# A streaming encoder layer: the opening's loads and first convolution, and the last tile's close, rearranged

**Profiler page.** How to read it: one execution, slowest core, us unless ns; L and a number is a source line. 1 busy time by engine, 2 the same in 40 slices (tenths; PEclk the granted TensorE clock), 3 DMA queues, 4 the chain that set the end, 5 groups by cost and what they waited for, 6 DMA issues and landing times.

```text
span 2560.9 us, 40253 instructions; the slowest of 8 cores (2539.1 to 2560.9 us)
## 1 busy us (share of the span) xinstructions
PE 2467.5 (96%) x12070; PEld 1133.0 (44%) x12070; DVE 1943.1 (76%) x3205; ACT 1141.8 (45%) x1715; POOL 1315.2 (51%) x1006
## 2 busy tenths in 40 slices
PE   5889999999999999999999999999999999999894
PEld 2345444444444444444444444444444444444342
DVE  3777797887979788787969788796978879697301
ACT  1554372635537263543626254462635346262520
POOL 3764284653818265472827447281735629182703
PEclk8999999999999999999999999999999999999886
DMA  9499599744647474564647455464746547364430
GB/s 193 113 189 216 174 221 245 230 172 170 215 148 236 148 226 153 170 210 159 223 155 231 153 176 203 165 214 148 231 152 198 192 153 226 140 222 148 148 117 33
DMA packets 79732, 462.25 MB, mean 181 GB/s; under 512 B 11648, under 2 KB 13952, under 8 KB 32672
## 3 DMA queue, kind: packets, MB, share of 16 engines
q1 hardware_dynamic: 61712, 380.92, 43.0%
q0 software_dynamic: 17808, 78.75, 15.3%
HBM read 448.94 MB, written 55.82 MB: 197 GB/s over the span
## 4 chain that ended last, share of the span: by engine, by line
PE 89%; POOL 4%; DMA 2%; issue 2%; DVE 2%; ACT 1%; DVEq 0%; POOLq 0%; SPq 0%; ACTq 0%
PE bank L449 33%; PE bank L431 33%; PE bank L309 12%; PE bank L395 8%; PE bank L338 1%; DMA sb_wring<-wblk 1%; PE bank L409 1%; DMA sb_vs<-sc 1%; POOL sb_xrt L1267 1%; POOL sb_xrt L1265 1%; POOL sb_ptmp L1206 0%; POOL sb_xrt L1255 0%; POOL sb_xrt L1231 0%; DVE sb_xrt L988 0%; PE bank L352 0%
## 5 line engine op out<-in xcount | busy, mean ns | idle before, releaser
L858 DVE SCALAR_TENSOR_TENSOR bank<-sb_vext,sb_params,bank 128x512 f32<-128x512 f32 x1740 | 1154.3, 750 | 0.0
L449 PE MATMUL bank<-sb_wring,sb_rb 128*128 128x512 bf16 x4064 | 895.3, 383 | 2.5 <-DMA sb_wring<-wblk 2.3
L431 PE MATMUL bank<-sb_hT,sb_wring 128*128 128x512 bf16 x4000 | 880.4, 383 | 0.8 <-ACT sb_rtmp L697 0.8
L449 PEld LDWEIGHTS bank<-sb_wring,sb_rb 128*128 128x128 bf16 x4064 | 399.9, 98 | 488.1 <-issue 43.0
L431 PEld LDWEIGHTS bank<-sb_hT,sb_wring 128*128 128x128 bf16 x4000 | 394.2, 99 | 481.9 <-issue 40.6
L1243 POOL TENSOR_TENSOR sb_stat<-sb_stat,sb_mhalf 128x1 f32<-128x1 f32 (+1 forms) x65 | 35.9, 552 | 756.6 <-DVE sb_stat L1039 756.5
L697 ACT ACTIVATE sb_rtmp<-bank 128x512 f32<-128x512 f32 x513 | 306.2, 597 | 219.3 <-PE bank L431 218.4
L706 ACT ACTIVATE sb_rb<-sb_rtmp 128x512 bf16<-128x512 f32 x512 | 323.5, 632 | 48.2 <-ACT sb_rtmp L697 1.5
L1026 DVE TENSOR_TENSOR sb_xrt<-bank,sb_xrt 128x512 f32<-128x512 f32 x128 | 88.2, 689 | 320.0 <-PE bank L449 319.7
L309 PE MATMUL bank<-sb_xT,sb_wring 128*128 128x512 bf16 x1440 | 323.9, 380 | 0.0
L610 ACT ACTIVATE sb_tmp<-sb_acc 128x512 f32<-128x512 f32 x64 | 38.3, 624 | 563.7 <-DVE sb_acc L863 563.3
(11 more groups left out here) (142 smaller groups left out, 1779.6 us busy)
## 6 DMA issues: line engine op xcount, KB each, us to landing
sb_wring<-wscr SPq DMA_DIRECT2D x305, 1024.0 KB, 5.0
sb_xrt<-xp SPq DMA_DIRECT2D x64, 512.0 KB, 14.1
yp<-sb_xrt POOLq DMA_DIRECT2D x64, 512.0 KB, 5.4
sb_wring<-wblk POOLq DMA_DIRECT2D x21, 1024.0 KB, 19.2
wscr<-sb_wring SPq DMA_DIRECT2D x18, 1024.0 KB, 12.7
sb_xT<-xpt POOLq DMA_DIRECT2D x15, 1024.0 KB, 16.0
sb_xrt<-wblk POOLq DMA_DIRECT2D x4, 1024.0 KB, 19.5
wscr<-sb_xrt SPq DMA_DIRECT2D x3, 1024.0 KB, 14.8
```

The costliest lines, as they stand in the source:

```text
L431: mm = pe.e.matmul(out, w[:, k, i * 128:(i + 1) * 128], HT(t)[:, k, 0:T], start=k == 0, stop=k == 7)
L449: mm = pe.e.matmul(o[0:n, :], rb[:, m, c * 128:(c + 1) * 128], w[:, k, :], start=qd == 0 and k == 0, stop=qd == 3 and k == 7)
L858: dve.e.scalar_tensor_tensor(out=o[:], in0=src, scalar=wk, in1=o[:], op0=ALU.mult, op1=ALU.add).then_inc(s_tap.h, s_tap.tick((t, c, k)))
```

**Timings so far.**

| what | before |
|---|---|
| time, median of 3 runs | 2560.97 us (2548.45 to 2561.39) |
| the profiled execution's time; its span, on core 5 | 2561.93 us; 2560.9 us |
| spans of the cores | 2539.1 to 2543.4 us; cores 4 and 5: 2558.4 and 2560.9 us |
| PE busy, span | 2467.5 us, 96% |
| DVE / ACT / POOL busy | 76% / 45% / 51% |
| granted TensorE clock from 2400 to 2480 us | 0.81 on cores 4 and 5, 1.00 on the other six |
| DMA share 120 to 140, 140 to 160, 160 to 180, 180 to 200, 200 to 240 us | 0.73, 0.95, 0.98, 1.03, 1.02 |
| PE busy from 2500 to 2530 us, and after that | 28.55 us, and 0.00 us |
| PE waits in the last tile for the normalized rows | 8.8 us in three waits |
| mean of one: root on POOL (L1243), ACT row pass (L725), POOL row operations (L1265, L1267) | 552, 1234, 2364, 2431 ns |

**Computes.**

```python
z = x @ w_in + b_in                       # 1024 -> 1536: u | a | g
v = a * sigmoid(g)                        # GLU
u_ext, v_ext = concat(hist_pool, u), concat(hist_conv, v)
mix = concat(pool_mixer(u_ext),           # trailing means over 2/4/8/16 frames minus the frame, group maps
             silu(LN(depthwise_conv31(v_ext))))
h = LN(alpha * x + mix @ w_out + b_out)
y = LN(alpha * h + relu(h @ w_up)**2 @ w_down)   # 1024 -> 4096 -> 1024
# outputs: y, the last 15 rows of u_ext, the last 30 of v_ext; prompt histories are zero
```

**Change tried.** The opening: the sample's history is loaded at the start, one plain load for each of the two states, into a buffer from which GpSimd copies it to its place; the five parameter rows come in one load to one partition and are spread over the 128 partitions by matmuls with a row of ones (`pe_rows`), scaled by ScalarE as they leave PSUM. Chunk 3 of the first convolution leaves PE (taps 0 to 12 on DVE, 13 to 30 on ScalarE and GpSimd). Two blocks of tile 1's input projection run ahead of tile 0's output projection, and the sample's window sums become joint operations over its four groups. The close: the last tile is transposed, and its first three up blocks are multiplied, in halves of 256 frames; the second half of the down projection goes row chunk by row chunk in the last two tiles; the last normalization is done by DVE in half rows, and SyncE stores each half.

```diff
--- before.py
+++ after.py
-K_PE, K_DVE, K_POOL = range(0, 6), range(6, 13), range(13, KC)
+K_DVE, K_POOL = range(0, 13), range(13, KC)
...
+        ts = acc[:, 1, 0:8 * TS].rearrange("p (a n) -> p a n", a=8)
+        rowsrc = xrt[0:1, 0:5, :]
+        onerow = lnq[0:1, 0:128]
...
+        def pe_rows(i):
+            pe.wait_ge(s_set, "onerow")
+            pe.wait_ge(s_row, 0)
+            for h in range(2):
+                o, freed = BK.take(("row", i, h), (s_rw, (i, h)))
+                if freed:
+                    pe.wait_ge(*freed)
+                pe.e.matmul(o[:], onerow, rowsrc[:, i, h * 512:(h + 1) * 512], start=True, stop=True).then_inc(s_sp.h, s_sp.tick((i, h)))
...
+        def pe_up_half(t, j, half, e):
+            w, sl = ring[slot[e]].rearrange("p (a n) -> p a n", a=8), slice(half * 256, half * 256 + 256)
+            wait_block(e)
+            for i in range(4):
+                mc = 4 * j + i
+                o, freed = BK.take(("up", t, mc, half), (s_relu, (t, mc, half)))
+                if freed:
+                    pe.wait_ge(*freed)
+                for k in range(8):
+                    if mc == 0:
+                        pe.wait_ge(s_hTa if k // 2 % 2 == 0 else s_hTd, (t, k, half))
+                    mm = pe.e.matmul(o[:, 0:256], w[:, k, i * 128:(i + 1) * 128], hT[:, k, sl], start=k == 0, stop=k == 7)
+                if half == 0:
+                    mm.then_inc(s_up.h, s_up.tick((t, mc, 0)))
+                else:
+                    mm.then_inc(s_up.h, s_up.tick((t, mc)))
+        def pe_down_rows(t, h, es, c):
+            o, freed = BK.take(("dn", t, h, c), (s_y1, (t, h, c)))
+            if freed:
+                pe.wait_ge(*freed)
+            for qd in range(4):
+                wait_block(es[qd])
+                w = ring[slot[es[qd]]].rearrange("p (a n) -> p a n", a=8)
+                for k in range(8):
+                    mm = pe.e.matmul(o[:], rb[:, qd * 8 + k, c * 128:(c + 1) * 128], w[:, k, :], start=qd + k == 0, stop=qd == 3 and k == 7)
+                mm.then_inc(s_dn.h, s_dn.tick((t, h, qd, c)))
...
         def pe_program():
+            for i in (4, 0, 1, 2):
+                pe_rows(i)
             pe_inproj_first()
             pe_inproj(0, 0, ("f", 0), (2, 3))
             pe_inproj("s", 0, ("f", 0))
+            pe_rows(3)
             pe_inproj(0, 1, ("f", 1))
             pe_inproj("s", 1, ("f", 1))
-            pe_conv_first(1, range(0, 6))
+            pe_conv_first(range(0, 6))
             pe_inproj(0, 2, ("f", 2))
             pe_inproj("s", 2, ("f", 2))
-            pe_conv_first(3, K_PE)
-            pe_conv_first(1, range(6, KC))
+            pe_conv_first(range(6, 22))
             pe_fold()
+            pe_conv_first(range(22, KC))
+            pe_inproj(1, 0, ("f", 0), (0, 1))
             pe_stats(0)
-            pe_inproj(1, 0, ("f", 0))
+            pe_inproj(1, 0, ("f", 0), (2, 3))
+            pe_inproj(1, 1, ("f", 1))
             pe_wout(0, (0, 3), (0, 4), (0,))
             pe_stats("s")
             pe_wout(0, (0, 3), (0, 4), (1, 2, 3))
-            pe_inproj(1, 1, ("f", 1))
             pe_wout("s", (0, 3), (0, 4))
...
+                if i == last:
+                    pe_last_pass()
+                    break
                 pe_wout(i, (i, 3), (i, 4))
-                if nx:
-                    pe_inproj(nx, 1, (i, 1))
-                pe_turn_rows(i, (i, 2) if nx else None)
+                pe_inproj(nx, 1, (i, 1))
+                pe_turn_rows(i, (i, 2))
                 for j in range(8):
                     pe_up(i, j, (i, 5 + j))
-                for h in range(2):
+                for qd in range(4):
+                    pe_down(i, 0, qd, (i, 13 + qd))
+                if nx < last:
                     for qd in range(4):
-                        if nx and h == 1 and qd == 2:
+                        if qd == 2:
                             pe_stats(nx)
-                        pe_down(i, h, qd, (i, 13 + 4 * h + qd))
+                        pe_down(i, 1, qd, (i, 17 + qd))
+                else:
+                    for c in range(4):
+                        if c == 2:
+                            pe_stats(nx)
+                        pe_down_rows(i, 1, [(i, 17 + qd) for qd in range(4)], c)
+        def pe_last_pass():
+            t = last
+            pe_wout(t, (t, 3), (t, 4), (0, 1, 2))
+            for p in range(4):
+                pe_transposes(t, p, 0)
+            pe_wout(t, (t, 3), (t, 4), (3,))
+            pe_up_half(t, 0, 0, (t, 5))
+            pe_up_half(t, 1, 0, (t, 6))
+            for p in range(4):
+                pe_transposes(t, p, 1)
+            pe_up_half(t, 2, 0, (t, 7))
+            for j in range(3):
+                pe_up_half(t, j, 1, (t, 5 + j))
+            for j in range(3, 8):
+                pe_up(t, j, (t, 5 + j))
+            for qd in range(4):
+                pe_down(t, 0, qd, (t, 13 + qd))
+            for c in range(4):
+                pe_down_rows(t, 1, [(t, 17 + qd) for qd in range(4)], c)
...
         def act_row(i, f):
-            act.wait_ge(s_row[i], 0)
-            act.e.activation(out=rows[i][:], in_=rows[i][:], func=AF.Identity, bias=0.0, scale=f).then_inc(s_rw.h, s_rw.tick(i))
+            for h in range(2):
+                act.wait_ge(s_sp, (i, h))
+                act.e.activation(out=rows[i][:, h * 512:(h + 1) * 512], in_=BK.of["row", i, h][:], func=AF.Copy, bias=0.0,
+                                 scale=f).then_inc(s_rw.h, s_rw.tick((i, h)))
...
         def act_program():
-            for b in range(2):
-                for t in (0, "s"):
-                    act_glu(t, 2 * b)
-                    act_glu(t, 2 * b + 1)
+            for i, f in ((4, 1.0 / ALPHA), (0, ALPHA), (1, ALPHA), (2, 1.0)):
+                act_row(i, f)
+            act_glu(0, 0)
+            act_glu(0, 1)
+            act_glu("s", 0)
+            act_glu("s", 1)
+            act_row(3, 1.0)
+            act_glu(0, 2)
+            act_glu(0, 3)
+            act_glu("s", 2)
+            act_glu("s", 3)
...
-            act_row(4, 1.0 / ALPHA)
-            act_row(0, ALPHA)
-            act_row(1, ALPHA)
-            act_prep(0, 0)
-            act_conv_first1()
             for g in range(4):
                 for h in range(2):
                     act_fold(h, g)
+            act_prep(0, 0)
+            act_conv_first1()
             for c in range(1, 4):
                 act_prep(0, c)
-            act_conv_ln(0)
+            act_mean_sq(0)
+            act_glu(1, 0)
+            act_glu(1, 1)
+            act_rstd_conv(0)
+            for c in range(4):
+                act_silu(0, c)
+            act_glu(1, 2)
+            act_glu(1, 3)
             for c in range(4):
                 act_prep("s", c)
-            act_glu(1, 0)
-            act_glu(1, 1)
             act_conv_ln("s")
             for i in tiles:
                 nx = i + 1 if i < last else None
...
+        def act_last_pass():
+            t = last
+            act_nb(t, 0)
+            act_nb(t, 1)
+            act_hT_half(t, 0, 0)
+            act_hT_half(t, 2, 0)
+            act_nb(t, 2)
+            for mc in range(4):
+                act_relu2(t, mc, 0)
+            act_nb(t, 3)
+            for mc in range(4, 8):
+                act_relu2(t, mc, 0)
+            act_hT_half(t, 0, 1)
+            act_hT_half(t, 2, 1)
+            for mc in range(8, 12):
+                act_relu2(t, mc, 0)
+            for mc in range(12):
+                act_relu2(t, mc, 1)
+            for mc in range(12, 32):
+                act_relu2(t, mc)
...
             if k == 0:
                 dve.wait_ge(s_zero, "v")
                 dve.wait_ge(s_v, (0, c))
-                dve.e.tensor_scalar(out=o[:], in0=src, scalar1=wk, scalar2=pcol(P_CB, c), op0=ALU.mult,
+                if c == 3:
+                    dve.wait_ge(s_acc, (0, 0))
+                dve.e.tensor_scalar(out=o[:], in0=src, scalar1=wk, scalar2=pcol(P_CB, c) if c < 3 else 0.0, op0=ALU.mult,
                                     op1=ALU.add).then_inc(s_tap.h, s_tap.tick((0, c, k)))
-            elif c == 3 and k == K_DVE[0]:
-                dve.wait_ge(s_v, (0, c))
-                dve.wait_ge(s_acc, (0, 0))
-                dve.wait_ge(s_cv, 3)
-                dve.e.scalar_tensor_tensor(out=o[:], in0=src, scalar=wk, in1=BK.of["cv", 3][:], op0=ALU.mult,
...
+        def dve_y_last(c):
+            s, x = stat2[c], xrow(last, c)
+            dve.wait_ge(s_rw, (3, 1))
+            dve.wait_ge(s_y1, (last, 1, c))
+            for h in range(2):
+                sl = slice(h * 512, h * 512 + 512)
+                dve.wait_ge(s_bn2, (last, 2, c))
+                dve.e.scalar_tensor_tensor(out=x[:, sl], in0=x[:, sl], scalar=s[:, 12:13], in1=rows[2][:, sl], op0=ALU.subtract,
+                                           op1=ALU.mult).then_inc(s_yd.h, s_yd.tick((c, h, 0)))
+            dve.wait_ge(s_rs2, (last, c))
+            for h in range(2):
```

(212 more changed lines are left out.)

163 lines of the change are left out of this document (88 added, 75 removed).

**Effect.** Run time went down by 1.5%.

The changed kernel took 2515.59 us (median of 4 runs, 2514.65 to 2517.63), the kernel before 2554.71 us in the same session (2547.49 to 2561.39): a ratio of 0.985, 95% interval 0.980 to 0.989.

The account below looks back on a forecast made before the run. TensorE is busy for 96% of the span, so only its waits at both ends can be won: 24 (close) + 4 (normalized rows) + 20 (opening) = 48 us, taking 2561 to about 2512 us, range 2488 to 2533.

Parts of the forecast that it names:

- the close: Behind PE's last matmul: the end, 32 us behind PE, shrinks to some 8 us with chunk-by-chunk down projection; removes 24 us.
- PE's waits for the last tile's normalized rows: Last tile: working in halves should take about 4 of the 8.8 us that PE waits.
- The opening: Start of the kernel: of some 25 us, 20 kept, because busy DMA from 140 to 240 us may give PE new waits.
- The wait for the sample's history: Opening: history issued at 22.18 us holds DVE, ScalarE, then PE for 12.7 us; loaded at the start it should hold nobody.
- The waits around the first normalization: Opening: these waits, 4.3 us and smaller, are partly filled by tile 1's blocks.
- The row matmuls: Opening: the 15.4 us before PE's first operands stay, and take in the row matmuls.
- New waits for weights: Opening: DMA, busy for 0.95 to 1.03 from 140 to 240 us, may give PE new waits; 20 of 25 us kept.
- Cores 4 and 5 ran the last tile at a clock of 0.81: Last tile: these cores ended about 20 us behind the others; if that goes, 2492 us instead of 2512.
- The strongest way to slower: Denser matmuls bring 0.81 for three more tiles on the slowest core, some 35 us each: about 2615 us; slower 0.03.

**Why the prediction came out right in its number, and wrong in one of its reasons.**

The forecast was 2512 us (2488 to 2533), the time 2515.59 us. (2561 us less the 48 us that were added up is 2513.)

What made the slowest core faster is the close, and it was sized well. The last matmul and the end lay 32.3 to 33.5 us apart before and 7.2 us after; 24 us had been forecast. PE's waits for the last tile's normalized rows fell from 8.8 to 2.6 us, where 4 us had been taken off. The changed close with the old opening ran at 2515.56 us against 2545.96 us before: the same time as the whole change. What the opening gains, the slowest core does not keep.

The opening was sized nearly well for a core at full clock: tile 0's first up matmul came 18.8 to 24.5 us earlier on the eight cores, where 20 had been kept of 25; with the changed opening and the old close, cores at full clock ended 16 us earlier. Its parts were not as forecast:
- The wait for the sample's history was undersized. It was priced at PE's own wait of 12.7 us on the slowest core; on the eight cores this wait was 11.8 to 15.7 us. With only these loads moved in the kernel before, the first up matmul came 16 us earlier in the mean of the cores (17.4 on core 3). Part of the rest is the clock: on core 3 twelve float32 matmuls behind the wait took 7.5 us before, with a granted clock of 0.58 from 40 to 60 us, and 5.4 us with the loads moved, at 1.00.
- The waits around the first normalization were to be partly filled by two blocks of tile 1. They were not: on core 3 the waits from the end of the first convolution to the first up matmul sum to 12.9 us before and 13.4 after. The blocks moved ahead, and the wait moved behind them.
- The row matmuls, which spread the parameter rows over the partitions, were to fit into PE's wait for its first operands. Eight of them took 14.0 us, 1.75 us each, and the first block of the input projection began at 18.3 us instead of 14.8 on core 3.
- New waits for weights, for which 5 us had been held back, sum to 1.3 to 6.7 us on a core before and 2.1 to 9.2 us after, in tiles 0 and 1. They went with ends of the cores at full clock that lie up to 10 us apart (2482.6 to 2492.2 us).

The step that failed is the one that carried these 20 us to the end: "Cores 4 and 5 ran the last tile at a clock of 0.81", a lag of 20 us that the sum kept as it was. In the profiled execution of the changed kernel no core was at 0.81 in the last tile. Nor was it a fixed part of the kernel before: in eleven executions of later sessions, at 2543.7 to 2555.1 us, no core had a mean clock below 0.981, where these two had 0.975. The changed kernel has a stretch of its own, in tile 0: two cores of that execution run at 0.81 from about 115 to 280 us, leave tile 0's down projection some 22 us behind a core at full clock, then wait longer for weights in tile 1 (9.2 against 3.6 us), and end 27 us behind (2513.6 against 2486.6 us). Since the slowest core is timed, this takes back what the opening gains. The number came out right by luck: a lag of 20 us stood in the sum, and the lag that was measured stands in another place and comes with the change. The strongest way to slower had named this mechanism (denser matmuls bring 0.81), but for three more tiles at 35 us; it was about one tile and 22 us, 27 with the waits behind it.

What brings it was narrowed down by runs. Three kernels have the whole changed opening: the changed kernel, the same with the old close, and the same with GpSimd's row operations in the close. In each of their eight executions two or more cores ran lower there, by the granted clock of the stretch in the profiled ones and by the cores' mean clocks in the others. With the five rows loaded as before instead of spread by matmuls, none had in two executions: 2495.5 and 2498.2 us. With the old opening plus early history plus row matmuls, none had in four (2535.68 us). So the row matmuls (or the absence of the five loads that they replace) bring it, together with the rest of the changed opening; the first half of this rests on two executions only. What it is about them is open. A busy PE alone is not it: before the clock fell, core 1 of the changed kernel had been busy on PE for 90.5 of the first 100 us, but the six cores of that execution that kept 1.00 had been for 89.2 to 91.0, and all cores of the kernel with the old opening, early history and row matmuls for 89.4 to 91.7. How many cores fall varies too: two in the profiled execution, but in another one cores 0 to 5 had mean clocks of 0.983 to 0.985 beside 0.995 and 0.996 on cores 6 and 7. Why these and not the others is open. The Trainium skill (TensorE: Matmul & The Clock Gate, Part 1) tells of a current limiter that takes a whole die to 13/16 of the full clock and holds it there while the load lasts. The level agrees with the 0.81 here; the rest does not, and the measurement counts: in the profiled execution two cores of a die kept 1.00 beside two at 0.81, and all eight held 1.00 from 480 to 2000 us with PE busy throughout.

**What to carry to other kernels.**

A serial chain of small steps behind the last matmul is won surest by the order of the last products: here finishing one row chunk after the other took 15 us off the end, moving the row work to a faster engine 11 more. A small load that is needed early is worth issuing before the large ones: moving the history loads brought tile 0's up projection forward by 16 us, more than the 12.7 us of PE's own wait on the core that was read. And where the slowest of eight cores is timed, look at the granted clock of every core before and after: in the profiled run some 21 us were won at the start on all eight cores and lost again on two. Idle time that looks free to fill may not be: leaving the row matmuls out made this kernel some 19 us faster.

**What the runs showed of the hardware that was not expected.**

- The stretch at 0.81 stood on two cores of a die at once: 0 and 1 in the changed kernel, 4 and 5 with the old close, 2 and 3 with GpSimd's row operations in the close, in their profiled runs; by the mean clocks of another run of the changed kernel it was cores 0 to 5. In the profiled runs it began at about 76 or 115 us and lasted some 160 us. Its level lies between the two at which PE otherwise runs: 0.50 (1.2 GHz), as from 40 to 50 us on core 3 before, while PE waited, and 1.00 (2.4 GHz).
- The first eight row matmuls (one row of 128 columns by 512 columns, float32) took 1.75 us each, the two later ones 0.96 us, though the profile gives a granted clock of 1.00 for both stretches: the first ones run at little more than half the pace. On core 3 the sixteen bf16 matmuls right behind the first eight took 5.87 us, the next sixteen 3.62 us. Before, when PE had been idle until then, it was 5.79 and 3.61 us: 14 us of row matmuls had not brought PE to its full pace.
- The sample's conv history (60 KB) took 26.7 us to land (core 5) when it was issued at 22 us behind the weight casts, in 128 x 4 pieces, and 6.3 us (core 3) when it was issued at the start in 128 plain rows. Which of the two made the difference was not tried.
